# Expert rows gathered through a table of token numbers, and only filled rows scattered back

### What does this kernel compute?

```python
def grouped_moe(h, router_w, router_b, w_gate, w_up, w_down):
    ...
    scores = jax.nn.sigmoid((ht @ router_w).astype(f32))
    sel = scores + router_b.astype(f32)
    ...
    _, idx = lax.top_k(jnp.where(in_group, sel, -jnp.inf), TOP_K)   # TOP_K = 2 of N_EXPERTS = 16
    w = jnp.take_along_axis(scores, idx, axis=-1)
    w = w / jnp.sum(w, axis=-1, keepdims=True)
    gates = jnp.sum(jax.nn.one_hot(idx, N_EXPERTS, dtype=f32) * w[..., None], axis=1).astype(h.dtype)
    out = jnp.zeros_like(ht)
    for e in range(N_EXPERTS):
        hid = jax.nn.silu(ht @ w_gate[e]) * (ht @ w_up[e])
        out = out + gates[:, e:e + 1] * (hid @ w_down[e])
    return out.reshape(shape)
```

### What does the change do?

The router no longer scatters h: GpSimd stores its 512 rows once, in token order. VectorE builds one-hot matrices of each token's slot and TensorE multiplies them with token numbers, which gives a table of the token number at each slot of each expert. GpSimd gathers the filled rows of each expert through that table, scatters the filled result rows to a tensor in token order, and skips the empty ones. At the end SyncE reads the results with plain loads. The tensor cleared in advance is y_rows (8 stores of 512 KB) in place of h_slots. SyncE no longer waits in the expert loop for scatters or for rows that have been turned. The code for the combine weights and the overflow list moves behind the start of expert 0.

```diff
-            for e in range(NEXP):
-                sp.dma_start(K.h_slots[1 + e * SLOTS:1 + (e + 1) * SLOTS, :], nothing).then_inc(cleared, 16)
-            for rows in (K.h_slots, K.y_slots):
-                sp.dma_start(rows[0:1, :], nothing[0:1, :]).then_inc(cleared, 16)
-            sp.wait_ge(cleared, 16 * (NEXP + 2))
+            for i in range(2 * ST):
+                sp.dma_start(K.y_rows[i * P:(i + 1) * P, :], nothing).then_inc(cleared, 16)
+            sp.wait_ge(cleared, 16 * 2 * ST)
...
-        pool.wait_ge(keyed, 1)
         for t in range(ST):
             pool.wait_ge(rows_done, 2 * t + 2)
-            for n in range(2):
-                pool.indirect_dma_start(K.h_slots, bass.IndirectOffsetOnAxis(K.put[:, n * ST + t:n * ST + t + 1], 0),
-                                        K.h_rows[:, t, :], None, bounds_check=NEXP * SLOTS, oob_is_err=False)\
-                    .then_inc(K.loaded, 16)
+            pool.dma_start(K.h_rows_out[t * P:(t + 1) * P, :], K.h_rows[:, t, :]).then_inc(K.loaded, 16)
...
+    def pe_table(pe):
+
+        pe.wait_ge(keyed, 1)
+        accumulate(pe, K.ps[:, 4, 0:NEXP],
+                   [(at_slot[i][:, t, :], row_of[:, i, t * NEXP:(t + 1) * NEXP]) for i in range(2) for t in range(ST)])\
+            .then_inc(table_done, 1)
...
-        far = gt[:, 0:2 * ST]
-        then(dve.tensor_scalar(far, spot, 0.5, 4096.0, ALU.is_lt, ALU.mult))
-        tt(far, far, spot, ALU.add)
-        dve.tensor_copy(K.put, far).then_inc(keyed, 1)
-        dve.tensor_copy(K.take, spot).then_inc(placed, 1)
...
         weights_low(1)
...
         weights_low(2)
         first_low(1)
         weights_low(3)
+        dve.wait_ge(picked, 2)
         for i in range(2):
-            tt(s16, k16, spot[:, i * ST:(i + 1) * ST].unsqueeze(2).broadcast_to([P, ST, NEXP]), ALU.is_equal)
-            tt(same, same, gates, ALU.mult)
-            then(dve.tensor_reduce(K.weight[:, i * ST:(i + 1) * ST], s16, AX.X, ALU.add))
-
+            nth = is_nth[:, i, :].rearrange("p (t e) -> p t e", e=NEXP)
+            tt(nth, k16, spot[:, i * ST:(i + 1) * ST].unsqueeze(2).broadcast_to([P, ST, NEXP]), ALU.is_equal)
+            tt(gt, is_nth[:, i, :], same, ALU.mult)
+            ranks = rank_of[:, i * ST:(i + 1) * ST]
+            then(dve.tensor_reduce(ranks, gt.rearrange("p (t e) -> p t e", e=NEXP), AX.X, ALU.add))
+            tt(row_of[:, i, :].rearrange("p (t e) -> p t e", e=NEXP), nth,
+               row_no[:, i * ST:(i + 1) * ST].unsqueeze(2).broadcast_to([P, ST, NEXP]), ALU.mult)
+            tt(at_slot[i], slot_no.unsqueeze(1).broadcast_to([P, ST, P]), ranks.unsqueeze(2).broadcast_to([P, ST, P]),
+               ALU.is_equal)
+        dve.wait_ge(chain, chain_count[0])
+        dve.memset(far, 0.0).then_inc(keyed, 1)
+
+    def dve_weights(dve):
+        then, tt = chained(dve)
+        for i in range(2):
+            tt(gt, is_nth[:, i, :], gates, ALU.mult)
+            then(dve.tensor_reduce(K.weight[:, i * ST:(i + 1) * ST], gt.rearrange("p (t e) -> p t e", e=NEXP), AX.X,
+                                   ALU.add))
+
+    def dve_index(dve):
+
+        then, tt = chained(dve)
+        dve.wait_ge(table_done, 1)
+        row = K.ps[:, 4, 0:NEXP]
+        then(dve.tensor_scalar(far, row, 0.5, 4096.0, ALU.is_lt, ALU.mult))
+        then(dve.scalar_tensor_tensor(far, row, -1.0, far, ALU.add, ALU.add))
+        then(dve.tensor_scalar(spread, far, S - 0.5, -float(S), ALU.is_gt, ALU.mult))
+        tt(spread, spread, far, ALU.add)
+        dve.tensor_copy(K.from_token, spread).then_inc(indexed, 1)
+        dve.tensor_copy(K.to_row, far).then_inc(indexed, 1)
...
-    silu, hid, y = K.at(140, 512), K.at(142, 512), K.at(144, 2, D)
+    silu, hid, y = K.at(166, 512), K.at(142, 512), K.at(144, 2, D)
...
-    def slots_of(v, e):
-        return v[1 + e * SLOTS:1 + (e + 1) * SLOTS, :]
-
     def sp_program(sp):
-        sp.wait_ge(picked, 2)
-        sp.wait_ge(K.loaded, K.loads(2 * ST))
-        for e in range(NEXP):
-            if e + 1 < NEXP:
-                if e >= 2:
-                    sp.wait_ge(rows_turned, e - 1)
-                sp.dma_start(rows[:, (e + 1) % 2, :], slots_of(K.h_slots, e + 1)).then_inc(rows_in[(e + 1) % 2], 16)
-            r.issue_until(sp, n0 + at[e, 1, 1] + 1 + RING)
+        r.issue_until(sp, n_mem + 4)
+        for stored in y_stored:
+            sp.wait_ge(stored, 16 * NEXP // 2)
+        for t in range(ST):
+            for n in range(2):
+                sp.dma_start(both[:, t, n, :], K.y_rows[n * S + t * P:n * S + (t + 1) * P, :])\
+                    .then_inc(K.gathered[t], 16)
         r.issue_until(sp, n_mem + 4 + RING)
         load_count(sp)
 
     def pool_program(pool):
-        for stored in y_stored:
-            pool.wait_ge(stored, 16 * NEXP // 2)
-        for t in range(ST):
-            for n in range(2):
-                pool.indirect_dma_start(both[:, t, n, :], None, K.y_slots,
-                                        bass.IndirectOffsetOnAxis(K.take[:, n * ST + t:n * ST + t + 1], 0),
-                                        bounds_check=NEXP * SLOTS, oob_is_err=False).then_inc(K.gathered[t], 16)
+        def take(e):
+
+            if e >= 3:
+                pool.wait_ge(rows_turned, e - 2)
+            pool.indirect_dma_start(rows[:, e % 2, :], None, K.h_rows_out,
+                                    bass.IndirectOffsetOnAxis(K.from_token[:, e:e + 1], 0), bounds_check=S - 1,
+                                    oob_is_err=False).then_inc(rows_in[e % 2], 16)
+
+        def put(e):
+
+            pool.wait_ge(y_out, 2 * e + 2)
+            pool.indirect_dma_start(K.y_rows, bass.IndirectOffsetOnAxis(K.to_row[:, e:e + 1], 0), y[:, e % 2, :], None,
+                                    bounds_check=2 * S - 1, oob_is_err=False).then_inc(y_stored[e % 2], 16)
+
+        pool.wait_ge(picked, 2)
+        pool.wait_ge(K.loaded, K.loads(ST))
+        pool.wait_ge(indexed, 2)
+        take(1)
+        take(2)
+        for e in range(NEXP):
+            if e + 3 < NEXP:
+                take(e + 3)
+            if e >= 1:
+                put(e - 1)
+        put(NEXP - 1)
         for t in range(ST):
             sq = x_sq[t]
...
             for m, free in ((0, silu_done), (1, hid_done)):
                 if e >= 1:
                     pe.wait_ge(free, e)
+                elif m == 1:
+                    pe_table(pe)
                 for h in range(2):
                     half(e, m, h, m, hg_hi, hg_lo, h == 0, h == 1)
...
             act.activation(y[:, e % 2, h * HALF:(h + 1) * HALF], K.ps[:, 3 + h, :], ACT.Copy).then_inc(y_out, 1)
-            if h == 1:
-                act.wait_ge(y_out, 2 * e + 2)
-                act.dma_start(slots_of(K.y_slots, e), y[:, e % 2, :]).then_inc(y_stored[e % 2], 16)
...
-                act.wait_ge(placed, 3)
+                act.wait_ge(table_done, 1)
             act.activation(silu, K.ps[:, 0, :], ACT.Silu).then_inc(silu_done, 1)
             high(c + 6)
             if e + 1 < NEXP:
...
             if e >= 1:
                 low_hidden(e - 1)
             low(c + 4)
+            if e == 0:
+                dve_weights(dve)
+                dve_index(dve)
             low(c + 5)
-            low(c + 6)
+            if e >= 1:
+                low(c + 6)
             dve.wait_ge(silu_done, e + 1)
             dve.wait_ge(spent, ended(e, 1))
             if e >= 1:
                 dve.wait_ge(hid_turned, e)
             dve.tensor_tensor(hid, K.ps[:, 1, :], silu, ALU.mult).then_inc(hid_done, 1)
+            if e == 0:
+                low(c + 6)
             if e + 1 < NEXP:
                 low_rows(e + 1)
+            if e == 0:
+                dve_overflow(dve)
             if e >= 1:
                 low(c + 7)
                 low(c + 8)
...
-        K.h_slots = nc.dram_tensor("h_slots", (1 + NEXP * SLOTS, D), F32).ap()
-        K.y_slots = nc.dram_tensor("y_slots", (1 + NEXP * SLOTS, D), F32).ap()
-        index = ctx.enter_context(nc.sbuf_tensor("slot_index", [P, 4 * ST], mybir.dt.int32))
-        K.put, K.take = index[:, 0:2 * ST], index[:, 2 * ST:4 * ST]
+        K.h_rows_out = nc.dram_tensor("h_rows_out", (S, D), F32).ap()
+        K.y_rows = nc.dram_tensor("y_rows", (2 * S, D), F32).ap()
+        index = ctx.enter_context(nc.sbuf_tensor("slot_index", [P, 2 * NEXP], mybir.dt.int32))
+        K.from_token, K.to_row = index[:, 0:NEXP], index[:, NEXP:2 * NEXP]
```

More of the change, by code:

```diff
@@ L24 @@
 NMARKS = 16
-NSIG = 55
+NSIG = 57
 VECS = [("c", 8), ("c_ctx", 8), ("b_mod", 48), ("norm1_g", 8), ("norm2_g", 8), ("q_norm_g", 1), ("k_norm_g", 1),
@@ L180, in __init__ @@
         self.ps = ctx.enter_context(nc.psum_tensor("ps", [P, 8, 512], F32))
-        self.router = ctx.enter_context(nc.sbuf_tensor("router", [P, (KD + 1) * NEXP + 2 * P], F32))
+        self.router = ctx.enter_context(nc.sbuf_tensor("router", [P, (KD + 1) * NEXP + 2 * P + 2 * ST], F32))
```

(62 more changed lines are left out.)

### Where does the old version spend its time?

The page is one execution under the profiler, slowest core; times in us unless marked ns, Lnnn a source line. Parts: engine busy times, 40 slices in busy tenths (PEclk is TensorE's granted clock), DMA queues, the critical chain, the costliest instruction groups (busy, mean ns, idle before and its releaser), DMA issues. The chain is left out here.

```text
span 2227.2 us, 23284 instructions
## 1 busy us (share of the span) xinstructions
PE 2070.4 (93%) x9310; PEld 1582.1 (71%) x9310; DVE 1151.3 (52%) x1426; ACT 853.5 (38%) x1065; POOL 575.2 (26%) x191
## 2 busy tenths in 40 slices
PE   6898999998889999789999989999899998999997
PEld 3667756573378888577777766787688876878886
DVE  3345558457763774678888568206503326223223
ACT  4441223233222223467777448315323323212221
POOL 0422300220034444200000123430244344433441
PEclk9999999999989999899999999999999999999999
DMA  7224200120044554399999933221123323222310
GB/s 250 95 76 166 95 20 1 57 79 12 0 151 142 189 189 152 128 336 368 375 386 388 332 98 98 82 89 34 34 90 99 106 98 114 94 94 75 113 38 38
DMA packets 172014, 299.67 MB, mean 135 GB/s; under 512 B 10211, under 2 KB 67754, under 8 KB 171912
## 3 DMA queue, kind: packets, MB, share of 16 engines
q1 hardware_dynamic: 166600, 279.93, 36.7%
q0 software_dynamic: 3008, 9.93, 1.3%
q10 hardware_dynamic: 2304, 8.39, 0.9%
HBM read 275.09 MB, written 23.13 MB: 134 GB/s over the span
## 5 line engine op out<-in xcount | busy, mean ns | idle before, releaser
L130 POOL TENSOR_TENSOR region<-weights,region 128x2048 fp32r<-128x2048 f32 (+2 forms) x94 | 368.2, 3921 | 954.1 <-ACT region L124 675.0
L258 PE MATMUL ps<-region 128*128 128x512 f32 (+1 forms) x1336 | 529.7, 396 | 29.2 <-DVE region L146 8.5
L261 PE MATMUL ps<-region 128*128 128x512 f32 (+1 forms) x1336 | 519.7, 389 | 0.0
L262 PE MATMUL ps<-region 128*128 128x512 f32 (+1 forms) x1336 | 519.1, 389 | 0.0
L258 PEld LDWEIGHTS ps<-region 128*128 128x128 f32 x1336 | 258.7, 194 | 92.0 <-POOL region L130 12.4
L261 PEld LDWEIGHTS ps<-region 128*128 128x128 f32 x1336 | 258.7, 194 | 51.8 <-issue 3.9
L262 PEld LDWEIGHTS ps<-region 128*128 128x128 f32 x1336 | 258.7, 194 | 50.6
L124 ACT ACTIVATE region<-weights 128x2048 fp32r<-128x2048 f32 (+3 forms) x95 | 152.9, 1613 | 246.7 <-PE ps L262 242.8
L3052 DVE TENSOR_TENSOR region<-weights,region 128x2048 fp32r<-128x2048 f32 x92 | 209.5, 2290 | 47.4 <-ACT region L2960 47.2
L2960 ACT ACTIVATE region<-weights 128x2048 fp32r<-128x2048 f32 x92 | 176.2, 1917 | 68.9 <-DMA weights<-moe_w_up 31.1
L301 PE MATMUL ps<-region 128*128 128x512 f32 x480 | 190.1, 396 | 6.8 <-DVE region L4168 4.2
(11 more groups left out here) (449 smaller groups left out, 2725.3 us busy)
## 6 DMA issues: line engine op xcount, KB each, us to landing
weights<-w_in SPq DMA_DIRECT2D x54, 1024.0 KB, 5.3
weights<-moe_w_gate SPq DMA_DIRECT2D x32, 1024.0 KB, 7.7
weights<-moe_w_up SPq DMA_DIRECT2D x32, 1024.0 KB, 8.8
weights<-moe_w_down SPq DMA_DIRECT2D x32, 1024.0 KB, 7.6
region<-w_mod_rows SPq DMA_DIRECT2D x32, 512.0 KB, 4.6
weights<-w_mlp_in SPq DMA_DIRECT2D x16, 1024.0 KB, 5.3
weights<-w_mlp_out SPq DMA_DIRECT2D x16, 1024.0 KB, 5.0
weights<-w_mod SPq DMA_DIRECT2D x8, 1024.0 KB, 9.5
```

Source lines behind the costliest of these rows:

```text
L130: eng.tensor_tensor(flat(self.part(K, n, 1)), flat(self.ring.view(n)), flat(self.part(K, n, 0)).bitcast(F32), ALU.subtract).then_inc(self. ...
L258: ins = pe.matmul(out, l_hi, r_hi, start=(start and k == 0), stop=False)
L261: pe.matmul(out, l_hi, r_lo, start=False, stop=False)
L262: ins = pe.matmul(out, l_lo, r_hi, start=False, stop=(stop and k == kt - 1))
```

### How fast was the old version?

| what | value |
|---|---|
| time, median of 3 runs | 2225.36 us |
| profiled execution: its own time, its span | 2229.02 us, 2227.2 us |
| mean granted TensorE clock | 0.97 |
| PE, DVE, ACT, POOL busy in the span | 93%, 52%, 38%, 26% |
| first and last issue of h_slots rows in the expert loop | 956.3, 1203.1 us |
| first and last issue of y_slots rows in the expert loop | 986.6, 1260.2 us |
| stores that clear h_slots, 512 KB each | 16, between 166.7 and 184 us |
| loads of h_slots rows, 512 KB each, median issue to landing | 15, 8.5 us |
| stores of y_slots rows, 512 KB each, median issue to landing | 16, 6.5 us |
| scatters of h, gathers of y (indirect), median to landing | 8 and 8, 8.8 and 6.1 us |

### Did it help?

Change in run time: -0.44%.

The kernel with the change takes 2218.68 us, the median of 7 runs (2213.83 to 2221.02), against 2225.36 us for 7 runs of the kernel before. The ratio is 0.9956 with an interval of 0.9942 to 0.9970, which is 7 to 13 us. The profiled execution took 2218.79 us, with a span of 2216.9 us.

A forecast was written before the change was run, and what follows sets the result against it. The prediction took the expert loop to be held almost equally by DMA engines and PE. Gains of 5 us steady and 8 us at the start, less 3 us of added work, made 10 us: 2215 us, range 2204 to 2226.

The forecast's parts named there:

- Steady gain: Expert loop: halved row traffic removes DMA time; 0.35 us gained for each of 15 experts, 5 us.
- The bound from TensorE's idle time: Expert loop: PE idles 3.4 of 50 us, so it can give back at most about 1.2 us per expert.
- Start of the loop: PE's 4.4 us wait for expert 1's rows behind scatters, and the low clock after it: 8 us gained.
- Cost of the added work: Ahead of the table, about 11 more small VectorE operations, partly hidden, then table products and index: 3 us lost.
- End of the loop: Behind the last store, plain loads replace gathers: left at zero.
- The strongest way to the other side: GpSimd's indirect transfers land late, PE waits 1 us per expert, start gains nothing: 2235 us; slower by over 0.3%: 0.11.

### Why the prediction came out right, and which of its steps missed

The measured outcome is 0.44% faster, 9.8 us by the ratio (7 to 13), and 2218.68 us lies in the range of 2204 to 2226 us about the predicted 2215. The main cause is DMA time: the transfers of rows in the expert loop were halved while the DMA engines were full (a busy share of 1.03 from 1000 to 1230 us). With all 128 rows of each expert moved again by the same gathers and scatters, the kernel took 2230.98 us, 0.5% more than the change on the same chip (ratios to the kernel before 1.0016 and 0.9965). With halved bytes and all else in the loop as before (512 of 1024 columns loaded and stored) the kernel before went to a ratio of 0.9924. With the same bytes as 64 of 128 rows it stayed at 0.9993, as the packets of the loads took 258 ns in place of 161: it is the time of the DMA engines that counts, and not the bytes. That the total of 10 us met the measured 9.8 us is partly chance: the steady gain was larger than predicted, the one at the start smaller, and a loss of 4.6 us was not foreseen. In the first profile the parts are 3.8 us at the start, 6.3 in the loop and 4.6 lost behind it, and the 10.3 us of the span are reached with 1.4 us ahead of the loop and at its end and 3.4 us in later code that did not change. In a second profile of the same kernel they are 3.7, 11.6 and 4.4 us lost, and later code gives nothing.

- **Steady gain, predicted 5 us, 0.35 us for each of 15 experts.** The mechanism was right and the size somewhat low. It measured 0.45 us for each of 14 intervals, 6.3 us, in one profile (19.16 to 18.70 us), and 0.83 us, 11.6 us, in a second one. The bound from TensorE's idle time, 1.2 us, held. (It was worked out with 18.2 us for an expert, from one store to the next; from silu to silu an expert took 19.16 us before, which makes it 1.3 us.) I counted only a part of it, as part of the idle time was not put down to data; yet with less row traffic TensorE's busy time went from 217.97 to 224.41 of 230 us, more than half of its idle time, so at least that share of it was a wait for data.
- **Start of the loop, predicted 8 us gained and 3 us of added work, 5 us in all.** It gained 3.8 us between the silus of expert 0 and expert 1 (23.81 to 20.07 us, and 20.09 again). Two causes were named, the rows of expert 1 behind the scatters and a low clock after the wait, and both are seen: TensorE's wait for these rows went from 4.4 to 1.7 us. From the first transpose of them to the end of the first eleven products behind it took 8.8 us before (960.34 to 969.13 us), at half clock, and 5.7 us after (959.28 to 965.01 us), at full clock; the eleven products alone took 4.8 and 2.6 us. That is 3.1 of the 3.8 us. The two go together in the profiles: where the wait was 3.8 to 4.5 us the mean clock from 950 to 970 us was 0.74 and the interval 23.5 to 23.8 us; with a wait of 3.2 to 3.3 us they were 0.91 and 20.4 to 20.5 us, with 1.7 to 2.6 us 1.00 and 20.1 to 21.0 us. (One profile stands apart, that of the kernel before with eight products added: 3.1 us, 0.83 and 23.5 us.) That the wait brings the low clock is argued from this and not shown by a run of its own. What the prediction missed is that the scatters were not all that held the rows. With a load that waited for no scatter, and the scatters still there, TensorE still waited 4.5 us and the kernel stayed at a ratio of 1.000: SyncE was held for 12.3 us by a small store of gates, issued while the scatters filled the DMA engines. Before, it had waited 10.3 us for the scatters and then 1.4 us for that store. The scatters need not go either: with rows of half the columns, loaded behind the same scatters, the wait was 3.2 us and the start gained 3.4 us. How much of the change's own gain comes from the missing scatters, how much from rows that GpSimd issues and how much from fewer bytes was not separated.
- **Cost of the added work, predicted 3 us.** It is part of the 3.8 us and was not measured by itself in the change. The table's products occupied TensorE for 2.0 us, from 946.6 us on, and TensorE's weight load waited only 0.5 us for VectorE there; the silu of expert 0 stood 14.3 us behind the last router products, 14.2 us before. With eight products of ones put there in the kernel before (1.9 us) the interval from the first silu to the second did not grow (23.5 us, 23.8 before), as TensorE's wait for rows shrank from 4.4 to 3.1 us. So TensorE's part of the 3 us was hidden in that wait; VectorE's part was not tried by itself.
- **End of the loop, predicted zero.** From the silu of expert 15 to the last reciprocal it took 51.6 us before, 50.6 us after and 52.3 us in a second profile of the kernel after, so zero stands.
- **What the prediction left out.** The sum had no term for TensorE's instruction stream. At the end of the stage that handles overfull experts all engines wait 5.2 us for TensorE, 0.5 us before, a loss of 4.6 us. Eight products of ones in the kernel before, where the change has the table's products, brought the same wait of 5.0 us and a ratio of 1.0029 (1.0012 to 1.0045). So it is the added instructions and not the table's data or the gathers. A packet of 16 KB of instructions lies in this wait in each of the four traces that have it, and none in the 6 us ahead of the same point in the seven others. That the place of the jump relative to the blocks of instructions decides it is the reading that fits; an added stretch that moves the jump back was not tried.
- **The strongest way to the other side, late indirect transfers and 2235 us.** It did not come. GpSimd's gathers took 7.6 us to land (median) and PE waited for one of 15, 1.7 us. The kernel with all rows moved by the same gathers and scatters, 2230.98 us, kept the steady pace of before (19.11 us) and had the loss of 5 us at the boundary.

### What carries over to other kernels?

Where a stretch has DMA engines that are always busy, price a transfer by the time of its packets, not by its bytes: 64 partitions of 4 KB saved nothing, 128 partitions of 2 KB saved 0.6 us of 19.2 in each expert. Where a wait is ended by a small transfer, look at what else is in the DMA engines at that time. Before a dependence is cut, look for the wait that stands right behind it: here one of 1.4 us took the place of one of 10.3 us, and nothing was gained. And where a program jumps over a body, look at that boundary in the trace after any change of the instruction count, even one far ahead of it; here it cost 5 us, about half of what the whole change gained.

### What did the runs show of the hardware?

- Sixteen more weight loads and as many products of TensorE, 340 to 350 us ahead of a jump, made every engine wait 5 us at the barrier behind it; the four traces of three kernels with these instructions have the wait (4.93 to 5.24 us), and the seven kernels without them have 0.54 us.
- Loads into partitions 0 to 63 alone took 258 ns for a packet of 4 KB, over all partitions 161 ns. Stores out of partitions 0 to 63 alone took 161 ns. The gathers and scatters of filled rows took 164 ns for a packet of 4 KB, both together, although slots are filled from the first on and half of them are filled on average; why these gathers are spared was not tried.
- A store of 32 KB took 12.4 us to land among the scatters and 5.0 us without them.
- TensorE's two clock levels are seen directly in the kernel before: after its wait of 4.4 us for rows products of 128x512 followed each other at 0.43 us, at a granted clock of 0.50, and at 0.23 us from 969 us on, at 1.00.
